# One 16 KB run per partition for the down weights of the experts, and every fourth column in the up matmuls

**Trace summary.** How to read it: one execution, slowest core, us unless ns; L and a number is a source line. 1 busy time by engine, 2 the same in 40 slices (tenths; PEclk the granted TensorE clock), 3 DMA queues, 4 the chain that set the end, 5 groups by cost and what they waited for, 6 DMA issues and landing times.

```text
span 1364.4 us, 22163 instructions
## 1 busy us (share of the span) xinstructions
PE 993.1 (73%) x9815; PEld 692.4 (51%) x9815; DVE 429.3 (31%) x855; ACT 333.6 (24%) x758; POOL 11.5 (1%) x24
## 2 busy tenths in 40 slices
PE   7988998756665665666799989886665566666565
PEld 5987885333333423333598879643332334334233
DVE  4578673211111111101356767621111111110111
ACT  4467642110111101011344763311010101101002
POOL 1000000000000000000000000000000000000000
PEclk9999999888878878787899999997788878888786
DMA  9933378999999999999983354699999999999991
GB/s 337 373 144 124 140 288 325 420 417 424 420 420 420 421 421 419 420 423 421 381 307 124 124 185 196 252 421 418 423 422 418 421 422 422 418 421 422 420 419 67
DMA packets 81152, 473.47 MB, mean 347 GB/s; under 512 B 3985, under 2 KB 6126, under 8 KB 64414
## 3 DMA queue, kind: packets, MB, share of 16 engines
q1 hardware_dynamic: 79472, 466.45, 84.3%
q0 software_dynamic: 1488, 5.48, 1.3%
q10 hardware_dynamic: 94, 0.07, 0.0%
HBM read 470.91 MB, written 1.07 MB: 346 GB/s over the span
## 4 chain that ended last, share of the span: by engine, by line
DMA 44%; PE 31%; SPq 11%; DVE 7%; ACT 5%; issue 1%; DVEq 0%; ACTq 0%
DMA ring<-in_w_exp_up_dram 40%; SPq L505 11%; PE psT L769 9%; DMA ring<-in_w_exp_down_dram 3%; PE psA L679 2%; ACT h L1055 2%; PE psA L680 2%; PE psA L681 2%; PE psT L777 2%; ACT gate_hi_r L1105 1%; DVE ring_r L1419 1%; DMA ring<-in_w_in_dram 1%; PE psA L854 1%; PE psA L855 1%; PE psA L856 1%
## 5 line engine op out<-in xcount | busy, mean ns | idle before, releaser
L1628 DVE TENSOR_TENSOR late<-moe,psT 128x128 f32<-128x128 f32 x64 | 18.4, 287 | 531.7 <-ACT moe L1231 531.7
L769 PE MATMUL psT<-ring,late 128*32 128x256 f32 x1408 | 108.5, 476 | 88.3 <-DMA ring<-in_w_exp_up_dram 88.3
L769 PE MATMUL psT<-ring,hT 128*32 128x256 f32 x1408 | 104.6, 463 | 73.1 <-DMA ring<-in_w_exp_up_dram 73.1
L1231 ACT ACTIVATE moe<-psT 128x128 f32<-128x128 f32 x64 | 17.7, 277 | 533.9 <-PE psT L769 533.9
L769 PEld LDWEIGHTS psT<-ring,late 128*32 128x32 f32 x1408 | 60.6, 136 | 134.8 <-issue 122.8
L681 PE MATMUL psA<-hT_hi_r,ring_r 128*128 128x256 f32 x448 | 125.8, 281 | 0.0
L769 PEld LDWEIGHTS psT<-ring,hT 128*32 128x32 f32 x1408 | 57.9, 133 | 117.2 <-issue 102.0
L1633 DVE COPY hT<-psT 32x256 f32<-32x256 f32 x128 | 54.3, 424 | 168.7 <-PE psT L777 167.9
L777 PE MATMUL psT<-ring,late 128*32 128x256 f32 x1408 | 88.0, 392 | 18.3 <-ACT late L1233 15.7
L769 PE MATMUL psT<-late 128*32 128x256 f32 x640 | 58.8, 547 | 50.0 <-DMA late<-in_w_exp_up_dram 50.0
L681 PEld LDWEIGHTS psA<-hT_hi_r,ring_r 128*128 128x128 f32 x448 | 84.9, 189 | 0.0
(11 more groups left out here) (328 smaller groups left out, 1637.5 us busy)
## 6 DMA issues: line engine op xcount, KB each, us to landing
ring<-in_w_exp_gate_dram SPq DMA_DIRECT2D x44, 2048.0 KB, 34.3
ring<-in_w_exp_up_dram SPq DMA_DIRECT2D x44, 2048.0 KB, 30.8
ring<-in_w_exp_down_dram SPq DMA_DIRECT2D x44, 2048.0 KB, 34.6
late<-in_w_exp_up_dram SPq DMA_DIRECT2D x21, 2048.0 KB, 30.7
late<-in_w_exp_gate_dram SPq DMA_DIRECT2D x21, 2048.0 KB, 33.7
late<-in_w_exp_down_dram SPq DMA_DIRECT2D x21, 2048.0 KB, 34.6
ring<-in_w_in_dram SPq DMA_DIRECT2D x16, 2048.0 KB, 23.2
ring<-in_w_out_dram SPq DMA_DIRECT2D x4, 2048.0 KB, 7.9
```

Of the source, the lines that this page charges most:

```text
L769: m = pe.matmul(psT[SLOTS * g:SLOTS * (g + 1), b, 0:2 * P], x_cols(k), gu[:, :, k, g * P:(g + 1) * P], start=(k == 0), stop=(k == KD - 1))
L1231: act.activation(sg[:, :], psT[:, e % 2, 0:P], ACT.Silu).then_inc(sg_ready, 1)
L1628: dve.tensor_tensor(hid[:, :], sg[:, :], psT[:, e % 2, P:2 * P], ALU.mult).then_inc(hid_ready, 1)
```

**Starting point.**

| what | before |
|---|---|
| median of three runs | 1368.13 us (1367.82 to 1370.23) |
| the profiled execution: its time, its span | 1366.36 us, 1364.4 us |
| PE busy | 993.1 us (73%) |
| DVE busy, ACT busy | 429.3 us, 333.6 us |
| transferred | 473.47 MB, mean 347 GB/s |
| share of the DMA engines, by 40 slices (tenths) | 9933378999999999999983354699999999999991 |
| chain that ended last | DMA 44%, PE 31%, SyncE's queue 11% |

**Computes.**

```python
# w_gate, w_up: (E, 1024, 512)   w_down: (E, 512, 1024)   for each layer
def expert_block(args):
    xb, e = args
    hid = jax.nn.silu(xb @ w_gate[e]) * (xb @ w_up[e])
    return hid @ w_down[e]
```

**Modification.** The view of the down weights in DRAM changes from `(k p) n -> p k n` to `(p k) n -> p k n`. Partition p held rows p, 128+p, 256+p and 384+p, which are four runs of 4 KB in DRAM; it now holds rows 4p to 4p+3, one run of 16 KB, as gate and up already do. Step j of the down matmuls then meets rows 4p+j. To bring hidden column 4p+j into that place, group g of the up matmuls takes the columns g, g+4, g+8, ... of gate and up in place of 128 adjacent ones; the matmul's moving operand has then a step of 4 elements (16 bytes) in SBUF. The number of instructions and of bytes is the same. The second round uses the same two functions.

```diff
             def weights_of(index, i):
 
                 name = ("w_exp_gate", "w_exp_up", "w_exp_down")[i]
-                order = "o (k p) n -> p (o k) n" if i == 2 else "o (p k) n -> p (o k) n"
-                return A[name].rearrange("l e a b -> (l e) a b")[ds(index, 1), :, :].rearrange(order, p=P)
+                return A[name].rearrange("l e a b -> (l e) a b")[ds(index, 1), :, :].rearrange("o (p k) n -> p (o k) n", p=P)
...
                     for g in range(4):
                         m = pe.matmul(psT[SLOTS * g:SLOTS * (g + 1), b, 0:2 * P], x_cols(k),
-                                      gu[:, :, k, g * P:(g + 1) * P], start=(k == 0), stop=(k == KD - 1))
+                                      gu[:, :, k, g:F:KF], start=(k == 0), stop=(k == KD - 1))
```

**Effect.** About level: a run takes 0.37% more time than it did.

| | before | after |
|---|---|---|
| median of 13 runs | 1369.03 us (1366.68 to 1374.73) | 1374.61 us (1372.17 to 1378.75) |
| span of the profiled execution | 1364.4 us | 1372.9 us |
| PE busy | 993.1 us (73%) | 1152.7 us (84%) |
| packets | 81152 | 56192 |

The kernel became slower: 1.0037 times the time before, interval 1.0025 to 1.0050, which is 3 to 7 us: well under 2%, but the interval leaves out 1.

The account below looks back on a forecast made before the run. The prediction took the weight transfers to bound the experts' stretch: 1368 us less 20 for longer runs plus 3 for the stride, with a little less gain as memory may set part of the rate, gave 1353 us, range 1337 to 1373.

Parts of the forecast that it names:

- the transfers are the bound of the experts' stretch: Experts' stretch: DMA always busy at 421 GB/s, 14.9 us per expert; TensorE, busy 65 of 100 us, waits.
- longer runs use the engines better: Down weights in 16 KB runs: 417 to 427 GB/s, 0.35 us saved per expert, 20 us over 58.
- The 417: Experts' stretch before: GB/s at full DMA share for the mixture, two thirds of it in 16 KB runs.
- a stretch of another kind: Projection stretch, weights in 2 KB runs: 172 GB/s at DMA share 0.46, taken as 374 at full share.
- the slow piece in each expert's 15 us fits the down matrix: Inside one expert: rate swings between 395 and 449 GB/s, which fits run length; not tied to the down weights.
- a slower up step is hidden in the middle of a layer: Up matmuls in mid-layer: the strided read's extra time is hidden, since TensorE waits for weights.
- the stride costs a third where it shows: Up steps at first expert, last (3.69 us) and second round (5.11 us): about 5 us; 3 taken.
- Its own rival, a doubled step: Rate stays 421 GB/s; up step adds 3.7 us at each layer's ends, 5 in second round: 1388 us; slower 0.20.

Follow-up runs that it names:

- the six kernels: The kernel before, the change, and four variants of stride, run length or plain ends: 1369.03, 1374.61, 1386.48, 1357.38, 1363.04 and 1425.10 us.

**Why the prediction was wrong: the stride was paid at the ends, and at double price.**

**The main cause.** The kernel got 5 us slower because two effects nearly cancel. The 16 KB runs save 12 us, and the strided reads cost 17 us. Both were measured by undoing one of them. With the stride kept and the down weights back in 4 KB runs the kernel took 1386.5 us against 1374.6, so the long runs are worth 11.9. With the long runs kept for 30 of 32 experts, and the first and last expert of each layer and the second round as before, it took 1357.4 us, so the stride at those few places is worth 17.2 (or a little more, as these few down matrices came in 4 KB runs again, which costs up to 1 us by the rates below). And 17.2 less 11.9 is 5.3; the medians lie 5.6 apart. Taken against the kernel before, measured beside them at 1369.7 us, the same two runs say the same: the stride with 4 KB runs costs 16.7 us, and the long runs with plain ends gain 12.4.

**That the transfers are the bound of the experts' stretch: right, between its ends.** The rate was 421 GB/s at full DMA share before, and the other kernels' rates followed the run length of the down matrices: 425 with 8 KB, 427 with 16 KB. The Trainium skill, page "DMA: Bandwidth & Descriptors", section "Where 436 GB/s comes from", puts the ceiling of the SBUF ports at about 435 GB/s; no run here went above 427 in the stretches of 100 us, which agrees. Single pieces of 5 us show up to 442 at a DMA share of 1.07; they are too short to be held against it.

**That longer runs use the engines better: right, but the gain was 12 us and not 20.** The forecast went from 417 to 427 GB/s. The 417 is the measured 421 divided by the DMA share of 1.01. On that scale the kernel after reached 427 divided by 1.01, which is 423: a gain of 6 GB/s and not of 10. That the measured rate also reads 427 is luck. The forecast took its cost per run from a stretch of another kind, 2 KB runs at 374 GB/s. Worked out again from 374 and 417, that fit gives about 425 for 16 KB runs, so 2 of the 10 were a slip in the sum, and a cost of 0.75 ns per run; the measured rates give 0.55 ns. From 421 to 427 an expert's 6.29 MB take 14.73 us in place of 14.94; 58 experts at 0.21 us are 12 us.

**That the slow piece in each expert's 15 us fits the down matrix: not settled.** Pieces of 5 us at 394 to 401 GB/s stood there before, and with the long runs none is below 419. But when the rows of a partition lay side by side and were fetched in 4 KB runs, the mean was 421 again while the pieces ran from 406 to 439. So the length of the runs sets the mean; what made the pieces at 395 is not shown.

**That a slower up step is hidden in the middle of a layer: right.** With strided reads in experts 1 to 30 and plain ones in 0 and 31, layer 0 took 439.9 us from the first up step to the last down step; with plain reads everywhere (a kernel that leaves out the order of columns, and so pairs wrong rows), 439.9 us as well. TensorE was busy 81 of 100 us there in place of 66, and the layer was no longer for it.

**That the stride costs a third where it shows: this step failed.** It costs 103%: 7.44 us against 3.66, both at the full clock. It shows at both ends of a layer. At the start all three experts' weights have landed, and the transfers stand still until the first up step frees its room. In the kernel after, the DMA engines moved 3 GB/s while that step ran (us, PE, PEld, DVE, ACT, POOL, clock, DMA share, GB/s):

```profile
217.50:224.00 6.50, 6.11 (x56) 1.75 (x48) 3.33 (x15) 0.74 (x2) 0.00 (x0) 1.00 0.01 3
```

So each us added there puts off every later load: layer 0's last up step began 3.7 us later after its first than with plain ends. At the end the last up step stands behind the last up weights, and the layer took 3.8 us more from there. Four such places at 3.8 us and 2.5 us in the second round are 17.7 us, against 17.2 by the runs. The forecast had these places right and the price wrong. No row gave it the third, and a third of 3.69 us at four places and of 5.11 us in the second round is 6.6 us, where it said about 5 and then took 3. Its own rival, a doubled step that costs 20 us, had the right size; with the gain of 12 us it would have given 1376 us. The measured median was 1374.6.

**Why doubled.** The cost depends on the step between the elements that are read: adjacent float32 elements 3.66 us for the up step, a step of 8 bytes 3.83, a step of 16 bytes 7.44. The Trainium skill, page "SBUF — State Buffer", section "Door 1: The DMA port swizzle", says that SBUF is read in lines of 16 bytes and that at least two hits in a line are needed for full bandwidth. These three times agree: a step of 8 bytes leaves two float32 values of use in a line, one of 16 bytes a single one. The same note calls strides up to 4 float32 free; the step of exactly 4 is the one that doubled here, so the measurement decides against that reading. Only float32 was run, and no run separates the lines from another cause that sets in between the steps of 8 and 16 bytes.

**What the clock did.** Before, TensorE waited for weights between experts (from 935 to 940 us it was busy 0.84 of 5 us), and the granted clock fell from 2.4 to 1.2 GHz (0.50) in these waits; the plain up step behind them took up to 6.4 us. With the strided reads it was busier, and the mean granted clock over the run rose from 0.885 to 0.955. For the up steps that isn't a gain: the strided matmuls have the same median of 632 to 634 ns at either level, as the last row below shows, 36 of whose 64 matmuls fall into the stretch at the half clock, beside the 632 ns of the first up step at the full clock. First the stretch, then the matmuls of the second round's up step, of the kernel after (ns min/median/max):

```profile
1344.00:1348.00 4.00, 3.95 (x36) 1.63 (x40) 0.00 (x0) 0.00 (x0) 0.00 (x0) 0.50 0.02 4
...
L768 PE MATMUL psT<-late,kdup x64: 629/634/677, 1344.0 to 1351.0; 128*32 128x256 f32 x64
```

A plain matmul takes 379 ns at the full clock and 634 at the half. That is why the second round's up step, half of it at the low clock before, lost only 2.5 us and not 3.8.

**What stays open.** The first up step of layer 0 began between 213.9 and 219.0 us over the six kernels, whose code up to there differs only in how the first down weights are loaded, and the stretch between the layers' experts was 1.6 us longer in the profiled execution of the kernel after than of the kernel before. No run was made to tell what decides either.

**What to carry to other kernels.**

Where the transfers are the bound, look for the two places in which they are not: before the first load that waits for room, and behind the last load. A slower compute step costs all that it adds there, however well it hides in between, and keeping the old form in just those steps turned a loss of 5 us into a gain of 12. A cost per run that is fitted to a stretch of another kind is a guess for this one: it made 20 us out of 12. So is a price for a step that no row shows, here a third where the step doubled; one run that times the step alone settles it. Before a layout asks TensorE for a strided operand, count the values that it uses of each 16 bytes: in float32 two were nearly free here, one doubled the step.

**What the runs showed of the hardware that was not expected.**

- Float32 moving operand of 256 columns, four groups of 32 rows in turn, full clock: median record 379 ns for adjacent elements, 387 for every second, 632 for every fourth. The last stays at 632 to 634 ns at the half clock, where the plain one takes 634 as well. So at every fourth element it isn't the granted clock that sets the time.
- A down matrix of 2 MB in 512, 256 or 128 runs gives 421, 425 and 427 GB/s for the mixture, or 14.94, 14.80 and 14.73 us per expert. The savings of 0.14 and 0.07 us fit a fixed cost of about 0.55 ns per run over all 16 engines, an estimate from these three rates, which are rounded to 1 GB/s.
